# Shifting the activation tiles of a three-layer fp32 kernel by 64 bytes in SBUF

## The edit

The 64-byte tile `fm` (16 fp32 of softmax statistics per partition in the third block's attention) is taken out of the end of the region at `YO` and allocated in front of `UO`. So `UO`, `OO`, `YO` and all tiles placed by them lie 64 bytes higher, at 0 modulo 128 as the weight ring does. The ring, the constants, `RA`, `tmp` and the tiles placed from the end of SBUF stay where they were. No instruction is added, removed or moved.

```diff
         gsc = sb([P, 8])
         cs = sb([P, 8])
         bgn = vec[:, VOFF["bg"]:VOFF["bg"] + 16]
+        fm = sb([P, 16])
         UO = cur[0]
         OO = UO + 65536
         YO = OO + 32768
...
         order_o = [(k, hf) for hf in range(2) for k in range(8)]
-        fm = Y([P, 16])
```

## What the kernel has to compute

```python
def first_block(x, p, norm_g, ...):
    h = x
    for i in range(DEPTH):                       # DEPTH = 2
        u = rms_norm(h, norm_g[i])
        if i % N_MIXERS == 0:
            y = windowed_gqa(u, a_w_in[j], a_sink[j], a_w_out[j])
        else:
            y = mla(u, b_w_in[j], b_q_norm[j], b_w_qb[j], b_kv_norm[j], b_w_kvb[j], b_w_out[j])
        h = h + y
        gate = jax.nn.sigmoid(rms_norm(h, ple_norm_g[i]) @ ple_w_gate[i])
        h = h + (p[i] @ ple_w[i]) * gate
    return rms_norm(h, final_norm_g)

def second_block(x, c, ...):
    ada = jax.nn.silu(c) @ w_ada + b_ada
    shift, scale, gate = jnp.split(ada, 3, axis=-1)
    h = _rmsnorm(x, norm_w) * (1.0 + scale[:, None, :]) + shift[:, None, :]
    proj = jnp.einsum("bsd,de->bse", h, w_in)
    y_ssm = _ssd_branch(z_ssm, xbc, dt_raw, ...)
    y_att = _fox_branch(q, k, v, z_att, f_logit, b_f)
    merged = g_ssm * (y_ssm @ w_proj_ssm) + g_att * (y_att @ w_proj_att)
    x = x + gate[:, None, :] * (merged @ w_out)
    return _rmsnorm(x, final_norm_w)
```

## Baseline

| what | value |
|---|---|
| time before, median of 3 | 2838.76 us (2838.16 to 2839.21) |
| the profiled execution | 2831.54 us, span 2830.2 us |
| PE busy | 2737.2 us (97%), 13692 matmuls |
| PEld busy | 2249.9 us (79%) |
| DVE, ACT, POOL busy | 60%, 49%, 32% |
| chain that ended last | PE 89%, of which the matmul helper (L343) 83% of the span |
| mean granted clock | 0.991 of full speed |

### Profiler output for the unedited kernel

How to read it: one execution, slowest core, us unless ns; L and a number is a source line. 1 busy time by engine, 2 the same in 40 slices (tenths; PEclk the granted TensorE clock), 3 DMA queues, 4 the chain that set the end, 5 groups by cost and what they waited for, 6 DMA issues and landing times.

```text
span 2830.2 us, 36562 instructions
## 1 busy us (share of the span) xinstructions
PE 2737.2 (97%) x13692; PEld 2249.9 (79%) x13692; DVE 1684.0 (60%) x2861; ACT 1387.1 (49%) x2550; POOL 908.0 (32%) x745
## 2 busy tenths in 40 slices
PE   8999989999999999999998999998999999999997
PEld 6778867777788888887876777776787888888876
DVE  6667775643278888887557874556552444443344
ACT  5767863434266767675346335542432343334222
POOL 0334441223365655562122221123541111111431
PEclk9999999999999999999999999999999999999999
DMA  3111131221100000003211310033342110111242
GB/s 135 41 31 42 36 124 68 91 83 38 39 10 13 10 11 10 11 31 112 73 47 36 112 38 23 23 126 104 115 146 99 37 36 24 30 30 31 82 149 75
DMA packets 62367, 167.68 MB, mean 59 GB/s; under 512 B 7024, under 2 KB 15856, under 8 KB 61040
## 3 DMA queue, kind: packets, MB, share of 16 engines
q1 hardware_dynamic: 62192, 165.34, 17.7%
HBM read 139.10 MB, written 26.21 MB: 58 GB/s over the span
## 4 chain that ended last, share of the span: by engine, by line
PE 89%; DVE 4%; ACT 3%; POOL 2%; issue 2%; DMA 0%; POOLq 0%; ACTq 0%; DVEq 0%
PE ps L343 83%; PE ps L461 4%; PE ps L3012 1%; PE ps L787 1%; POOL t L1779 0%; POOL t L1327 0%; POOL t L1331 0%; ACT t L327 0%; DVE t L3370 0%; DMA t<-in_wflat 0%; DVE t L2337 0%; DVE t L1906 0%; DVE t L563 0%; ACT t L826 0%; POOL t L1329 0%
## 5 line engine op out<-in xcount | busy, mean ns | idle before, releaser
L343 PE MATMUL ps<-t,t 128*128 128x512 f32 (+8 forms) x11804 | 2579.0, 377 | 68.7 <-POOL t L2690 10.9
L343 PEld LDWEIGHTS ps<-t,t 128*128 128x128 f32 (+4 forms) x11804 | 2048.5, 185 | 528.9 <-issue 68.5
L334 POOL TENSOR_TENSOR t<-t,t 128x1024 fp32r<-128x1024 f32 (+2 forms) x151 | 322.6, 2137 | 1131.2 <-ACT t L327 769.4
L327 ACT ACTIVATE t<-t 128x1024 fp32r<-128x1024 f32 (+2 forms) x187 | 167.8, 898 | 437.5 <-PE ps L343 437.1
L1719 DVE TENSOR_TENSOR t<-ps,t 128x512 fp32r<-128x512 f32 x256 | 164.6, 684 | 33.3 <-ACT t L1627 31.2
L1779 POOL TENSOR_SCALAR t<-t,t 128x1024 f32<-128x1024 f32 x128 | 143.6, 1122 | 119.3 <-DVE t L1725 114.3
L461 PE MATMUL ps<-t,t 128*128 128x128 f32 x1176 | 157.4, 274 | 11.5 <-POOL t L1779 9.2
L461 PEld LDWEIGHTS ps<-t,t 128*128 128x128 f32 x1176 | 132.7, 141 | 30.2 <-issue 14.4
L1732 DVE TENSOR_REDUCE t<-ps 128x1 f32<-128x1024 f32 x128 | 154.2, 1204 | 0.5 <-PE ps L343 0.5
L1635 ACT ACTIVATE t<-ps,t 128x1024 f32<-128x1024 f32 x128 | 142.9, 1117 | 3.5 <-DVE t L1732 3.3
L1627 ACT ACTIVATE t<-ps 128x512 fp32r<-128x512 f32 x256 | 139.0, 591 | 9.4 <-PE ps L461 5.5
(11 more groups left out here) (245 smaller groups left out, 2537.6 us busy)
## 6 DMA issues: line engine op xcount, KB each, us to landing
t<-in_wflat SPq DMA_DIRECT2D x138, 512.0 KB, 3.6
t<-in_wada SPq DMA_DIRECT2D x48, 256.0 KB, 4.9
t<-in_wflat SPq DMA_DIRECT2D x9, 1024.0 KB, 5.9
t<-in_xT SPq DMA_DIRECT2D x16, 512.0 KB, 7.2
md<-t SPq DMA_DIRECT2D x30, 256.0 KB, 3.2
t<-md SPq DMA_DIRECT2D x30, 256.0 KB, 4.0
t<-in_wflat SPq DMA_DIRECT2D x32, 128.0 KB, 2.0
hd<-t SPq DMA_DIRECT2D x8, 512.0 KB, 3.1
```

The lines of the kernel that those rows point to most:

```text
L327: ac.activation(parts(i)[0][:, 0:n], raw[i % 2][:, 0:n], ACT.Copy).then_inc(*on.up(ac, "whi", i))
L334: e.tensor_tensor(lo[:, 0:n], raw[i % 2][:, 0:n], hi[:, 0:n], ALU.subtract) \
L343: return pe.matmul(o, l, r, start=start, stop=stop)
```

## Expected

The prediction took TensorE to bound the kernel, busy for 97% of the span, mostly with 8448 512-column matmuls. At 0 ns gained on each, the sum was 0: no change, 2838 us, range 2826 to 2846 us.

## Timing with the edit

Run time went down by 1.4%.

| | before | after |
|---|---|---|
| median | 2838.66 us (2838.16 to 2839.21) | 2795.79 us (2793.86 to 2800.24) |
| ratio | | 0.9857 (95% interval 0.9844 to 0.9870; the two medians alone give 0.985) |
| span of the profiled execution | 2830.2 us | 2793.6 us |
| PE busy | 2737.2 us | 2697.8 us |
| PEld busy | 2249.9 us | 2250.3 us |

The kernel became 1.4% faster. The span fell by 36.6 us and PE's busy time by 39.4 us; the other engines did the same work in the same time, at the same clock.

A forecast was written before the change was run, and what follows sets the result against it.

The forecast's parts named there:

- Agreement gives no faster spacing: Kernel before: third-block matmuls with agreeing addresses take 231.7 ns, ring-weight ones 227.2 ns, so matching modulo 128 gains nothing.
- 8448 x 0 ns: The forecast's sum over all 512-column matmuls with 128 rows: 0 gained; even 0.6 ns each would be 5 us.
- The cost of a ring matmul: Unhindered 512-column matmuls, weights at 0 and moving operand at 64 modulo 128: 100.00 us / 434 and 150.00 us / 649.
- nothing but the rate of reading operands could change: Whole kernel: no instruction, wait or transfer is removed, so only the rate at which operands are read can alter.
- said to keep their relation: The 768 MLA score matmuls have both operands behind the ring, so their relative addresses stay the same; no size given.
- The strongest way to the other side: Matching spares a load-read conflict: 5 ns on 8448 matmuls, 42 us, time 2797 us; chance 0.18 for faster by over 0.2%.

## Review

### Why the prediction was wrong

**The cause of the gain.** Most of TensorE's time goes to streams of 512-column fp32r matmuls, each with a weight load of its own that overlaps the matmul before (in these streams it starts 2 to 4 ns after that matmul). The weights come through a ring of tiles ahead of the activations. When the ring's address and the moving operand's agree modulo 256, the stream runs at 227.4 to 227.6 ns a matmul, from one start to the next; at the distances of 128, 160, 192 and 224 that were run, it runs at 232.5 to 234.2 ns. Distances of 32, 64 and 96 weren't run. Before the change the ring's weights lay at 128 modulo 256 and the activations at 64, and 6897 matmuls went at 233.34 ns; afterwards both lay at 128, and they went at 227.44 ns: 5.9 ns x 6897 = 40.7 us, of which 3.8 us were given back where matmuls wait; the span fell by 36.6 us. That it is the relation, and not the activations' new address, was shown from both sides: with the activations left at their new place and the weights moved away by 64 bytes, the kernel took 2835.87 us against 2834.68 us of the kernel before; with the activations left at their old place and the weights moved 960 bytes to meet them, it took 2797.94 us against 2835.06 us.

**The step "Agreement gives no faster spacing" failed.** The prediction compared, in the trace of the kernel before, 24 matmuls of the third weight block, which lies among the activations (231.7 ns each), with ring weights (227.2 ns each), and put the gain at 8448 x 0 ns. The runs show 5.9 ns on each of 6897 matmuls in its place. It was the right comparison, and both numbers were misread. The 24 were timed from the first start to the next operation, so their mean held the 314 ns of the first and five distances of 229 to 235 ns in which the stream settles; from the seventh on they went at 226 or 227 ns. The other group, 102 matmuls in one line of the timeline, was not all of 512 columns: the last six have 256, with starts 112 to 119 ns apart. Taken start to start, the 96 real ones swing between 231 and 236 ns and never settle. So the trace of before held the answer, 227 against 233 ns, and the mean of a short run and a count over mixed shapes turned it round.

**The cost of a ring matmul, put at 230.4 and 231.1 ns, was too low, and hid the difference.** It came from windows of 100 and 150 us divided by all matmuls in them. Of the 434 in the first window 20 are others: 16 have a single column and 4 are passes of two-pass fp32 sums. Without them and without waits a ring matmul cost 233.3 ns.

**That nothing but the rate of reading operands could change held, as far as the other engines show it.** The busy times of VectorE, ScalarE and GpSimd stayed within 0.3%, and the weight load stayed at 189 ns. The scores of the latent attention (MLA), said to keep their relation, gave 1.2 us of their 208.6 us; with the weights moved 960 bytes up and these operands left in place they gave 1.1 us, so it isn't from their own addresses, and its cause stays open.

**The strongest way to the other side is what happened.** It supposed that agreement spares 5 ns on each of 8448 matmuls, 42 us, and a time of 2797 us. That this comes so near the measured 2795.79 us is in part luck: the 5 ns were assumed, and fewer matmuls (6897 in the ring) gained more each (5.9 ns). It also held a run of 24 too short to show the gain, but these 24 do show it, from the seventh on.

**The description of the change was itself not quite the cause.** With the weights alone moved up by 64 bytes, the addresses agree modulo 128 but lie 128 apart modulo 256; that gave only 0.2% (2828.70 us against 2834.68 us, 232.5 ns a matmul). The change worked because its 64 bytes also made the addresses agree modulo 256.

Why a distance matters at all isn't settled. The weight load's own length didn't change (189 ns), only the idle time between loads. All ring weights share one address modulo 256, so no run tells whether a matmul's own weights count or the next ones, which load while it runs. The Trainium skill's page "TensorE: Matmul & The Clock Gate", in Part 2, "Step-by-step: what each phase is for", step 1, says that TensorE has two independent read ports, so that loading the next weights takes nothing from the running matmul's reads. The runs show that the two aren't without effect on each other: in the kernel after the change, with the activations left in place and the weights moved by 64 bytes, the spacing went from 227.4 to 233.3 ns; whether it is in the reads that this arises, no run shows. By the formula in "Back-to-back issue gap" on the same page of the Trainium skill, N / 2.4 + 2.5 ns for the gap of an isolated matmul, 512 columns would take 216 ns as an estimate, and the page puts a sustained stream with weight loads below that, at about 131 ns. The measurement differs, and decides: no stream here, matched or not, settled under 226 ns.

### What to carry to other kernels

In a kernel that TensorE bounds, with a weight load for each 512-column fp32r matmul, place the stationary and the moving tiles so that their addresses agree modulo 256: here this was worth 1.4% for moving one 64-byte tile, and slices that step by a multiple of 256 bytes keep it. Other types weren't run. To find out from a trace, list the starts of single matmuls of one shape in a run of some dozens and look at the settled distances; a mean over a short run holds the break ahead of it, and a count over a window or a merged group holds other shapes.

### What was not expected of the hardware

- The spacing of 512-column fp32r matmuls depends on where two tiles lie relative to each other: 227.4 to 227.6 ns at distances of 0 and 256, and 232.5, 234.2, 233.3 and 233.2 ns at 128, 160, 192 and 224 modulo 256.
- A stream settles only after some matmuls: in the runs shown, two to five distances of 229 to 236 ns behind the first, and then 226 to 227 ns where the operands agree.
- The 128-column transposes don't show it: some 1,290 of their spacings went from a distance of 64 to one of 0 with the change, and stayed as they were (110.5 ns before, 110.7 ns after, those of 200 ns or more left out).
